# Weighted head sum moved to TensorE, and attention masks multiplied in after the exponential

**Profiler page.** The page is one execution under the profiler, slowest core; times in us unless marked ns, Lnnn a source line. Parts: engine busy times, 40 slices in busy tenths (PEclk is TensorE's granted clock), DMA queues, the critical chain, the costliest instruction groups (busy, mean ns, idle before and its releaser), DMA issues.

```text
span 10488.4 us, 116451 instructions; the slowest of 8 cores (10466.4 to 10488.4 us)
## 1 busy us (share of the span) xinstructions
PE 6361.4 (61%) x32846; PEld 2942.7 (28%) x32846; DVE 4354.8 (42%) x8692; ACT 3695.7 (35%) x6998; POOL 260.7 (2%) x154
## 2 busy tenths in 40 slices
PE   4323444554455365827257889889895555448888
PEld 2111111111111122313123334334332222235555
DVE  3577777777777774020333222121101222213333
ACT  2222433443344353422234555555552222112222
POOL 0000000000000000000000000000001000010000
PEclk9555555555555555557555555555555777779888
DMA  3000000000000000020000000000002111130000
GB/s 91 2 3 0 3 3 1 3 1 3 1 1 3 0 1 3 17 72 29 1 3 3 3 3 1 3 3 1 3 1 83 35 40 35 69 110 33 25 33 25
DMA packets 61809, 195.87 MB, mean 19 GB/s; under 512 B 6928, under 2 KB 24208, under 8 KB 57488
## 3 DMA queue, kind: packets, MB, share of 16 engines
q1 hardware_dynamic: 61200, 188.42, 5.3%
HBM read 146.46 MB, written 41.94 MB: 18 GB/s over the span
## 4 chain that ended last, share of the span: by engine, by line
PE 51%; DVE 27%; ACT 8%; issue 7%; DMA 5%; DVEq 1%; POOL 1%; ACTq 0%; SPq 0%; POOLq 0%
DVE arena L463 15%; PE bank L521 10%; PE bank L528 9%; PE bank L553 5%; PE bank L1165 4%; PE bank L1177 4%; PE bank L429 3%; PE bank L324 2%; DMA arena<-x 2%; PE bank L1023 2%; PE bank L534 2%; PE bank L1064 2%; DVE arena L468 1%; ACT arena L885 1%; PE bank L882 1%
## 5 line engine op out<-in xcount | busy, mean ns | idle before, releaser
L543 ACT ACTIVATE arena<-bank,arena 128x512 bf16<-128x512 f32 (+1 forms) x2784 | 1748.7, 630 | 1161.2 <-PE bank L528 734.6
L463 DVE TENSOR_SCALAR_CACHE_REDUCE arena<-arena 128x128 uint8<-128x128 f32 (+31 forms) x640 | 1543.7, 2412 | 78.1 <-DVE arena L468 3.8
L521 PE MATMUL bank<-arena 64*128 64x512 bf16 (+1 forms) x2784 | 1521.8, 547 | 0.1
L528 PE MATMUL bank<-arena 128*128 128x512 bf16 (+3 forms) x2304 | 1318.4, 572 | 9.4 <-ACT arena L885 9.1
L485 PE MATMUL bank<-arena 128*128 128x128 bf16 x528 | 68.5, 304 | 2028.8 <-DVE arena L475 1997.1
L553 PE MATMUL bank<-arena 128*128 128x65 bf16 x9648 | 1067.8, 245 | 125.6 <-ACT arena L543 95.5
L553 PEld LDWEIGHTS bank<-arena 128*128 128x128 bf16 x9648 | 806.0, 130 | 686.8 <-issue 659.1
L444 DVE SCALAR_TENSOR_TENSOR arena<-arena 128x512 f32<-128x512 f32 (+2 forms) x1008 | 712.2, 707 | 333.9 <-ACT arena L435 275.8
L488 ACT ACTIVATE arena<-bank 128x1024 bf16<-128x1024 bf16 (+4 forms) x80 | 70.0, 875 | 2046.0 <-PE bank L485 2000.6
L435 ACT ACTIVATE arena<-bank,arena 128x512 f32<-128x512 f32 (+3 forms) x1152 | 713.5, 650 | 134.5 <-DVE arena L444 51.5
L244 PE MATMUL bank<-arena 128*128 128x128 bf16 x1024 | 124.6, 298 | 1007.3 <-DVE arena L239 1007.3
(11 more groups left out here) (146 smaller groups left out, 6450.9 us busy)
## 6 DMA issues: line engine op xcount, KB each, us to landing
arena<-x SPq DMA_DIRECT2D x96, 512.0 KB, 3.6
x_scratch<-arena SPq DMA_DIRECT2D x32, 512.0 KB, 3.0
arena<-w_mlp_in SPq DMA_DIRECT2D x16, 1024.0 KB, 5.9
arena<-w_mlp_out SPq DMA_DIRECT2D x16, 1024.0 KB, 6.6
arena<-x_scratch SPq DMA_DIRECT2D x32, 512.0 KB, 4.9
out<-arena SPq DMA_DIRECT2D x32, 512.0 KB, 2.7
arena<-wg SPq DMA_DIRECT2D x8, 1024.0 KB, 6.4
arena<-wfb SPq DMA_DIRECT2D x10, 512.0 KB, 3.3
```

The source lines that it names most:

```text
L463: K.op("dve", lambda e: e.tensor_scalar(out=junk[:, 0:Wd], in0=sw, scalar1=bs[:, 3:4], scalar2=0.0, op0=ALU.is_gt, op1=ALU.add, accum_out= ...
L521: K.op("pe", lambda e, bk=bk, j=j, col0=col0, col1=col1, ne=len(extra): e.matmul(banks[bk][:, col0:col1], kT[pb:pb + 64, j * 128:(j + 1) * ...
L528: K.op("pe", lambda e, bk=bk, col0=col0, col1=col1, mt=ex[1], last=last: e.matmul(banks[bk][:, col0:col1], ident, mt[:, col0:col1], start= ...
L543: K.op("act", lambda e, bk=bk, p_=p_, col0=col0, col1=col1: e.activation(out=pT[p_][:, col0:col1], in_=banks[bk][:, col0:col1], func=AF.Ex ...
```

**Starting point.**

- measured, median of 2: 10519.69 us
- profiled execution, its own time: 10489.98 us
- profiled execution, span of the slowest core: 10488.4 us
- spans of the 8 cores: 10466.4 to 10488.4 us
- PE busy: 6361.4 us (61%)
- DVE busy: 4354.8 us (42%)
- ACT busy: 3695.7 us (35%)
- POOL busy: 260.7 us (2%)
- chain that ended last: PE 51%, DVE 27%, ACT 8%
- mean granted TensorE clock: 0.600

**Reference program.**

```python
# branch A: for each query, score all keys with 8 small heads, keep the 256 best
s_h = jnp.einsum('bqhd,bsd->bqhs', qi, k_i).astype(jnp.float32)
score = jnp.einsum('bqh,bqhs->bqs', wi, jax.nn.relu(s_h))
score = jnp.where(causal[None], score, -jnp.inf)
_, idx = lax.top_k(score, k_top)                 # k_top = 256
...
p = masked_softmax(logits, (dist >= 0)[:, :, None, :])
o = jnp.einsum('bqhk,bqkd->bqhd', p.astype(v_sel.dtype), v_sel)

# branch B: 16 of 64 key blocks are kept for each query and group
_, sel = lax.top_k(score, n_sel)
...
p_s = masked_softmax(logit_s, (dist_s >= 0)[:, :, :, None, :])
```

**Patch.** In the indexer, the eight scaled relus are now summed by TensorE: each is multiplied by a diagonal matrix that holds the sign of the weight (`dsg`, bfloat16) and accumulated in bank 0, then ScalarE copies the chunk to the score. The relu is written in bfloat16 to one of three buffers, and the score matmul of the next head is issued before the sum of the present one. In attention, the mask is now 0 or 1 and is multiplied into the exponential's output, by GpSimd in branch A and by VectorE in branch B, in place of the identity matmul. Branch A's attention uses two result banks in place of three.

```diff
-                rbuf = [A.alloc([128, 512], F32) for _ in range(2)]
+                rbuf = [A.alloc([128, 512], BF16) for _ in range(3)]
+                dsg = [A.alloc([128, 8, 128], BF16) for _ in range(2)]
-                AT = {..., "abanks": [5, 6, 0], "sbanks": [3, 4]}
+                AT = {..., "abanks": [5, 6], "sbanks": [3, 4], "mask_eng": "pool"}
 def dsa_indexer(i):
+                    dq = i % 2
+                    K.op("dve", lambda e: e.tensor_tensor(out=dsg[dq], in0=ident.unsqueeze(1).to_broadcast([128, 8, 128]),
+                                                          in1=wsgn[:, i, :].unsqueeze(2).to_broadcast([128, 8, 128]), op=ALU.mult),
+                         reads=[cB, wiB], writes=[dsgB[dq]])
+                    def s_mm(ch, cols, h):
+                        bk = [1, 2][cnt["ix"] % 2]
+                        ...   # the score matmul of before, unchanged
+                        return bk
                     for ch in range(nch):
                         cols = min(512, Wd - 512 * ch)
+                        nxt = s_mm(ch, cols, 0)
                         for h in range(8):
+                            bk = nxt
+                            if h + 1 < 8:
+                                nxt = s_mm(ch, cols, h + 1)
                             K.op("act", ... e.activation(out=rbuf[r_][:, 0:cols], in_=banks[bk][:, 0:cols], func=AF.Relu, scale=wabs[:, i, h:h + 1]), ...)
-                            if h == 0:
-                                K.op("dve", ... e.tensor_scalar(out=sl, in0=rbuf[r_], scalar1=wsgn[:, i, h:h + 1], op0=ALU.mult), ...)
-                            else:
-                                K.op("dve", ... e.scalar_tensor_tensor(out=sl, in0=rbuf[r_], scalar=wsgn[:, i, h:h + 1], in1=sl,
-                                                                       op0=ALU.mult, op1=ALU.add), ...)
+                            K.op("pe", ... e.matmul(banks[0][:, 0:cols], dsg[dq][:, h, :], rbuf[r_][:, 0:cols],
+                                                    start=(h == 0), stop=(h == 7)), ..., signal=(h == 7))
                             yield
+                        K.op("act", ... e.activation(out=score[:, ch * 512:ch * 512 + cols], in_=banks[0][:, 0:cols], func=AF.Copy), ...)
                     ...
-                    mneg = (score <= threshold) * NEG
+                    mneg = (score > threshold)
 def attention(...):
   stageA:
-                        if mt is not None:
-                            extra.append(("m", mt))        # the identity matmul with the mask tile
   stageB:
                         K.op("act", ... e.activation(out=pT[p_][:, col0:col1], in_=banks[bk][:, col0:col1], func=AF.Exp, ...), ...)
+                        if mt is not None:
+                            K.op(AT["mask_eng"], ... e.tensor_tensor(out=pT[p_][:, col0:col1], in0=pT[p_][:, col0:col1],
+                                                                     in1=mt[:, col0:col1], op=ALU.mult),
+                                reads=[pTB[p_], maskB], writes=[pTB[p_]])
 nsa_phase:
+                    AT["mask_eng"] = "dve"
-                    seln = (scS < m8[15]) * NEG
+                    seln = (scS >= m8[15])
```

More of the change, by code:

```diff
@@ L381, in attn_phases @@
                 mtB2 = [Buf("mnegT0"), Buf("mnegT1")]
-                rbuf = [A.alloc([128, 512], F32) for _ in range(2)]
-                rbB = [Buf("rb0"), Buf("rb1")]
+                rbuf = [A.alloc([128, 512], BF16) for _ in range(3)]
+                rbB = [Buf("rb0"), Buf("rb1"), Buf("rb2")]
+                dsg = [A.alloc([128, 8, 128], BF16) for _ in range(2)]
+                dsgB = [Buf("dsg0"), Buf("dsg1")]
                 pT = [A.alloc([128, 512], BF16) for _ in range(4)]
@@ L394, in attn_phases @@
                     dbv = dbg_oa.rearrange("(n p) d -> p n d", p=128)
-                AT = {"pT": pT, "pTB": pTB, "rinv": rinv, "rvB": rvB, "abanks": [5, 6, 0], "sbanks": [3, 4]}
+                AT = {"pT": pT, "pTB": pTB, "rinv": rinv, "rvB": rvB, "abanks": [5, 6], "sbanks": [3, 4], "mask_eng": "pool"}
                 WSCALE = (8 ** -0.5) * (32 ** -0.5)
@@ L422, in dsa_indexer @@
                     nch = (Wd + 511) // 512
+                    dq = i % 2
[4 more added lines that the diff above has]
+                        bk = [1, 2][cnt["ix"] % 2]
+                        cnt["ix"] += 1
+                        pb = 32 * (h % 4)
+                        K.op("pe", lambda e: e.matmul(
+                            banks[bk][:, 0:cols], qiT[pb:pb + 32, h // 4, i * 128:(i + 1) * 128],
+                            kiT4[pb:pb + 32, ch * 512:ch * 512 + cols], start=True, stop=True, tile_position=(pb, 0)),
+                            reads=[qiB, kiB], writes=[bankB[bk]])
+                        return bk
                     for ch in range(nch):
                         cols = min(512, Wd - 512 * ch)
+                        nxt = s_mm(ch, cols, 0)
                         for h in range(8):
[L426 to L433, removed]
+                            bk = nxt
+                            if h + 1 < 8:
+                                nxt = s_mm(ch, cols, h + 1)
+                            r_ = cnt["r"] % 3
                             cnt["r"] += 1
@@ L437, in dsa_indexer @@
                                 reads=[bankB[bk], wiB], writes=[rbB[r_]])
-                            sl = score[:, ch * 512:ch * 512 + cols]
-                            if h == 0:
-                                K.op("dve", lambda e, r_=r_, h=h, cols=cols, sl=sl: e.tensor_scalar(
-                                    out=sl, in0=rbuf[r_][:, 0:cols], scalar1=wsgn[:, i, h:h + 1], scalar2=None, op0=ALU.mult),
-                                    reads=[rbB[r_], wiB], writes=[scB])
-                            else:
-                                K.op("dve", lambda e, r_=r_, h=h, cols=cols, sl=sl: e.scalar_tensor_tensor(
-                                    out=sl, in0=rbuf[r_][:, 0:cols], scalar=wsgn[:, i, h:h + 1], in1=sl, op0=ALU.mult, op1=ALU.add),
-                                    reads=[rbB[r_], wiB, scB], writes=[scB])
+                            K.op("pe", lambda e, r_=r_, h=h, cols=cols: e.matmul(banks[0][:, 0:cols], dsg[dq][:, h, :], rbuf[r_][:, 0:cols],
+                                                                               start=(h == 0), stop=(h == 7)),
+                                 reads=[dsgB[dq], rbB[r_]], writes=[bankB[0]], signal=(h == 7))
                             yield
+                        K.op("act", lambda e, ch=ch, cols=cols: e.activation(out=score[:, ch * 512:ch * 512 + cols], in_=banks[0][:, 0:cols], func=AF.Copy),
+                             reads=[bankB[0]], writes=[scB])
                     sw = score[:, 0:Wd]
@@ L474, in dsa_indexer @@
                          reads=[bsB], writes=[bsB])
-                    K.op("dve", lambda e, m_=m_: e.tensor_scalar(out=mneg[m_][:, 0:Wd], in0=sw, scalar1=bs[:, 3:4], scalar2=NEG,
-                                                                 op0=ALU.is_le, op1=ALU.mult), reads=[scB, bsB], writes=[mnB[m_]])
+                    K.op("dve", lambda e, m_=m_: e.tensor_scalar(out=mneg[m_][:, 0:Wd], in0=sw, scalar1=bs[:, 3:4], scalar2=None,
+                                                                 op0=ALU.is_gt), reads=[scB, bsB], writes=[mnB[m_]])
                     tl = i % 4
@@ L536, in stageA @@
                                     reads=[cB], writes=[bankB[bk]], signal=last)
-                        return (j, bk, col0, col1, i_min, i_max)
+                        return (j, bk, col0, col1, i_min, i_max, mt)
                     def stageB(info):
-                        j, bk, col0, col1, i_min, i_max = info
+                        j, bk, col0, col1, i_min, i_max, mt = info
                         p_ = cnt["p"] % npT
@@ L545, in stageB @@
                             reads=[bankB[bk], cB], writes=[pTB[p_]])
+                        if mt is not None:
+                            K.op(AT["mask_eng"], lambda e, p_=p_, col0=col0, col1=col1, mt=mt: e.tensor_tensor(
+                                out=pT[p_][:, col0:col1], in0=pT[p_][:, col0:col1], in1=mt[:, col0:col1], op=ALU.mult),
+                                reads=[pTB[p_], maskB], writes=[pTB[p_]])
                         return p_
                     def stageC(info, p_):
-                        j, bk, col0, col1, i_min, i_max = info
+                        j, bk, col0, col1, i_min, i_max, mt = info
                         ntl = i_max + 1 - i_min
@@ L845, in compressed_tile @@
                             K.op("dve", lambda e: e.max(out=m8[:, 8:16], in_=scW), reads=[ssB], writes=[ssB])
-                            K.op("dve", lambda e, g=g: e.tensor_scalar(out=seln[par][:, tl, g, :], in0=scS, scalar1=m8[:, 15:16], scalar2=NEG, op0=ALU.is_lt, op1=ALU.mult),
```

(1 more changed line is left out.)

**Predicted.** It took TensorE to bound the score parts and VectorE the search, with rounds becoming a waiting chain after the change. Sum: 10,520 + 500 + 120 + 30 - 120 = 11,050 us, range 10,600 to 11,350.

**After the run.** New time over old: 1.1287, so slower.

The change makes the kernel 12.9% slower: median 11,874.21 us (11 runs, 11,850.55 to 12,025.42) against 10,550.32 us for the kernel before, timed beside it; ratio 1.1287, 95% interval 1.126 to 1.1314. The range was 10,600 to 11,350 us.

A forecast was written before the change was run, and what follows sets the result against it.

The forecast's parts named there:

- The way to a faster kernel that I had named: Score parts and second stage: ScalarE gets far enough ahead that sign matmuls never wait; about 10,150 us; over 2% faster, chance 0.12.
- VectorE's score additions were already hidden, and the search stays: Indexed stage: taking 1008 additions of 707 ns off VectorE gains nothing, as TensorE fills the score part; the search remains.
- A round becomes a chain of about 3.0 us, +500: Score parts: matmul, exponential, relus, sign matmul in series; 0.2 to 0.6 us more for each of 1152 score steps.
- +120 for the copies: Score parts: 144 bank-to-score copies on ScalarE, about 0.69 us each plus a wait, stand on the same chain; +120 us.
- a rate of 1.67: Score parts: about 1.67 score steps go with one attention step, so the chain counted 1.67 relus of 0.69 us.
- GpSimd's multiply of the mask +30 us, because only the last tile group shows it: Indexed attention: 0.6 to 1.2 us per multiply, mostly inside the longer round, except in the last group; +30 us.
- The second stage (branch B) gains 120 us: Second stage: half of 2304 mask matmuls go, but exponential and multiply lie between matmuls; step 1.30 to about 1.2 us, -120.

**Why the prediction was right about the direction and wrong about the size.**

**The main cause.** The eight relus of a score were summed by TensorE, one matmul with a diagonal of signs for each (the sign matmul), in place of VectorE. That change alone takes the kernel to 11,779 us (ratio 1.121), of the 11,854 us (1.1287) with the whole change. It acts in the score parts, the stretches in which the scores of a block of 128 queries are made; between them VectorE searches the threshold of the block. TensorE was the full engine of the score parts (78.95 of 80 us busy), VectorE was not (47.23), and the new matmul stands in TensorE's fixed order behind a relu of the same round (one attention step and its score steps). The score parts grew from 1455 to 2516 us: TensorE's own work in them by 434 us, its idle time by 627, and 599 us of idle time stand before sign matmuls that waited for a relu. Of the 1061 us, 458 went when only the order was changed and the sign matmul came two score steps later; cutting 56% of its columns after that, in a kernel that so leaves out part of the score, brought 123 more. The way to a faster kernel that I had named needed sign matmuls that never wait. The same edit takes away one of three result banks of the attention; with the head sum alone changed TensorE waited 2.9 us for their zeroing, so that is not the cause.

**"VectorE's score additions were already hidden, and the search stays": right.** VectorE lost its 1008 additions and the span did not gain from it. The search took 2283 us before and 2323 after; the 40 us are VectorE's own instructions, held by GpSimd's multiplies (last section).

**"A round becomes a chain of about 3.0 us, +500, and +120 for the copies": right mechanism, mis-sized.** I had +620 in all; the score parts measured +1061, or 1061/1152 = 0.92 us for each score step against the forecast 0.2 to 0.6 and the copies. The chain ran over all relus of the round and then one sign matmul. A round with two score steps, which is what a rate of 1.67 mostly means, goes another way after the first relu: TensorE has a sign matmul, the look-ahead score matmul and a second sign matmul to do, one after the other, 1.79 us (3704.01 to 3705.80) where I had a second relu and one sign matmul, 0.69 + 0.44 = 1.13. The round shown lasts 4.06 us, where 0.60 + 0.69 + 2 x 0.69 + 0.44 + 0.15 gives 3.26; the rest of the gap is in the hand-overs. The 376 rounds of this kind went from 1.97 to 4.04 us on average, and all rounds from 2.09 to 3.69, where I had 2.04 and 3.0. And a thing of the kernel before was in part lost that I had not seen in its rows: two 32-row score matmuls side by side took 0.54 us together (3939.84 to 3940.38). With a full-height sign matmul between them they do not stand side by side. This is a small part: 358 such pairs started less than 0.5 us apart before and 120 after, and at 0.54 us for a matmul alone the difference comes to an estimated 70 us of TensorE's time. The Trainium skill, "TensorEngine Tiling (Array Packing)", section "Tiling Modes", says that different row tiles can run in parallel and that changing the mode drains the array. This trace agrees with the first. Of the second it shows only that a 512-column matmul before another height holds TensorE for 0.53 us, against 0.40 to 0.44 before the same height; I had counted 0.44 for each. In the round shown, the 32-row matmul before the second sign matmul held it for 0.75 us (3704.53 to 3705.28), which no run explains.

**"GpSimd's multiply of the mask +30 us, because only the last tile group shows it": wrong.** The multiply takes 1.15 us for 512 columns, inside my estimate of 0.6 to 1.2. But I had taken only its length, and not how close its reader stands. In the last tile group, without background work, the attention step went from 1.33 to 1.68 us on average: +92 us. With the masks moved and the head sum left on VectorE, the score parts grew by 189 us; in the full change the longer rounds mostly hide the multiply (8 us came back there when the value matmuls were issued one attention step later, 51 when the sign matmuls had been delayed as well).

**"The second stage (branch B) gains 120 us": wrong sign.** It lost 210 us up to the end of branch B. Some 47 of these lie in the projections ahead of it, where the granted clock was 0.59 against 0.63; with the head sum alone changed, which leaves branch B as it was, the same stretch also ran at 0.59 and branch B took 48 us more. The other 163 are the mask: with the masks alone changed the stretch grew by 161 us, with the projections at 0.63. I had the step fall from 1.30 to 1.2 us, which takes VectorE's queue as empty, but VectorE also works on the softmax of the compressed branch, in order, and waits there for ScalarE. VectorE and then TensorE in the kernel after:

```profile
8707.00 0.15 DVE L814 TENSOR_SCALAR arena<-arena 128x1 f32<-128x1 f32 x1
8707.92 0.15 DVE L818 TENSOR_SCALAR arena<-arena 128x1 f32<-128x1 f32 x1 [0.77 <-ACT arena L816]
8708.53 0.16 DVE L820 RECIPROCAL arena<-arena 128x1 f32<-128x1 f32 x1 [0.46 <-DVE arena L818]
8708.80 0.36 DVE L821 TENSOR_SCALAR arena<-arena 128x255 bf16<-128x255 f32 x1
8709.07 0.75 DVE L555 TENSOR_TENSOR arena<-arena 128x512 bf16<-128x512 bf16 x2
```

```profile
8707.17 0.60 PE L529 MATMUL bank<-arena 64*128 64x512 bf16 x1
8709.76 0.38 PE L565 MATMUL bank<-arena 128*128 128x65 bf16 x4 [1.99 <-DVE arena L555]
```

The multiply (L555) stands behind the softmax chain, and the value matmuls lose 1.99 us. Over the stage they wait 581.6 us for a multiply. By the instruction that VectorE did just before it, 189 us of this stand behind the softmax chain (L821), 148 behind VectorE's work on attention results and block selection (L873, L859), 37 behind another multiply, and 205 before multiplies that found VectorE idle and waited for their exponential. So about two thirds of it are other work in VectorE's queue, which my step of 1.2 us left out. The saving that I credited is real, though: with the value matmuls issued one attention step later a step of 0.87 us was reached, and branch B took 3344 us, 192 less than before the change.

**Sum.** Forecast +500 +120 +30 -120 = +530; in the traces +1061 (score parts with copies), +40, +92, +210, and -18 in the rest, together +1385. The spans differ by 1383; the other 2 us lie ahead of the first search.

**What stays open.** With the sign matmuls two score steps later and the value matmuls one attention step later the kernel takes 10,879 us, and its score parts are still 552 us longer than before. 350 us of this are TensorE's own work: the sign matmuls less the mask matmuls, and the lost overlap. 202 are idle time; there the look-ahead score matmul, which with two banks must wait for the relu of the same round, waits 185 us, against 86 for the score matmul of the kernel before. The copies were not tried apart, and what they cost is open.

**What to carry to other kernels.**

Before moving work to another engine, read which engine is full in that very stretch and not in the whole span: here VectorE was full in the search (92.75 of 100 us) and had room in the score parts (47.23 of 80), where the moved work was, and TensorE had none. In a fixed interleaving, an operation put between two matmuls needs distance as well as speed: go round the in-order queues once and ask whether its input was made in an earlier round; two score steps of delay brought back 391 us for the sign matmuls, and one attention step 482 us for the masks, with no work changed. When a matmul saving is expected, first look whether a multiply put in its place shares a queue with a chain that itself waits.

**What the runs showed of the hardware.**

GpSimd's multiply and some VectorE instructions, most of which read two tensors, get in each other's way. In the kernel after, during the search:

```profile
3534.37 0.15 DVE L476 TENSOR_SCALAR arena<-arena 128x1 f32<-128x1 f32 x1
3534.41 1.15 POOL L555 TENSOR_TENSOR arena<-arena 128x512 bf16<-128x512 bf16 x1 [0.71 <-ACT arena L551]
3534.63 0.95 DVE L478 SCALAR_TENSOR_TENSOR arena<-arena 128x1 f32<-128x1 f32 x1
```

The one-column L478 usually takes 0.22 us; here it takes 0.95 and ends at 3535.58, with the multiply of GpSimd (3535.56). The one-input L476 beside it is not held: all 40 that ran beside a GpSimd multiply took 0.15 us. But another instruction with one input tensor is held, L469, which multiplies 20 columns by a scalar column and takes 0.24 us otherwise:

```profile
2108.30 2.30 POOL L555 TENSOR_TENSOR arena<-arena 128x512 bf16<-128x512 bf16 x2 [1.04 <-ACT arena L551]
2109.57 1.06 DVE L469 TENSOR_SCALAR arena<-arena 128x20 f32<-128x20 f32 x1
```

The search was 36 to 56 us longer in every kernel with GpSimd multiplies (2319 to 2339 against 2282 and 2283). In the kernel after, VectorE's instructions in it took 41 us more than before, 15 of them in L478, and its idle time there was the same. It goes both ways: with the masks alone changed, GpSimd's multiply took up to 1699 ns beside VectorE's additions, and the additions up to 1743. The Trainium skill, "GPSIMD Engine Reference", section "Specifications", names this contention for VectorE instructions that have two SBUF inputs or run in a 2-port mode. The traces agree with the first; whether L469 ran in such a mode no run shows. Its section "Engine selection" has GpSimd about 2 times slower on two-input work; here it was 1071 ns against VectorE's 403, or 2.7 times, for the same bfloat16 multiply.
